# Two reorderings in a two-layer decoder kernel: SyncE's queue of state loads and stores, and tile 2's norm among the first tiles

### What is the reference?

```python
def trunk(x, gla_states, ...):              # two layers, plain residual adds
    for i in range(2):
        h = rmsnorm(x, norm_g[i])
        if i == 0:
            y, s = gla_mixer(h, gla_states[0], ...)       # layer 0
        else:
            y, vrows = cmlp_mixer(h, ...)                 # layer 1
        x = x + y
    return rmsnorm(x, norm_final), s, vrows

def gla_mixer(h, s0, w_in, w_a_up, b_a_up, g_onorm, w_out):
    q, k, v, gate, a_low = split(h @ w_in)                # 512, 512, 1024, 1024, 16 columns
    log_a = log_sigmoid(a_low @ w_a_up + b_a_up) / 16
    o, s_new = gla_chunked(q, k, v, log_a, s0)            # S_t = diag(a_t) S_{t-1} + k_t^T v_t ; o_t = q_t S_t
    o = rmsnorm(o, g_onorm) * silu(gate)
    return o @ w_out, s_new
```

### Which lines change?

Three things are edited. (1) On SP, a turn of the loop now runs `keep_x1(s-2)`, `load_S(u+3)` (the state load whose slot was stored in the turn before, as second), `load_x(s+3)`, `store_S(u)`, `store_S(u+1)`, `load_S(u+4)`, with u = 2(s-5) the turn's first unit. Number and content of the transfers stay. (2) In the beginning, tile 2's sum on PE stands ahead of tile 1's v and gate-up instead of behind them, `norm_rs(2)` on ACT ahead of the copy of tile 1's v, `norm_h(2)` on DVE ahead of the cast of piece 4, and PE's 10 filler matmuls ahead of tile 2's `gla_alow` are gone. (3) The bank string is another one, 100 digits long.

```diff
-BANKS = "012345670123546071235460721354607215346072154307643062715347015346234720156034721635407243516702317062435170246327056143714563207514326031476520152760"
+BANKS = "0123456701235460127546301725463017542630175462013620371542610542637261705430261753246017624531072150"
@@ gla_alow (PE)
             if t == 0:
                 pe.wait_ge(alow_cast, 1)
-            elif t == 2:
-                keep_busy(ps, 10)
             wait_h(pe, t)
@@ PE
         gla_alow(1)
+        ones_direct(2)
         gla_v(1, 0)
         gla_gate_up(1)
-        ones_direct(2)
         gla_alow(2)
@@ SP
         for s in range(5, NT):
             keep_x1(s - 2)
+            u = 2 * (s - S0)
+            if S0 < s < S1 and u - 1 + NSB < 16:
+                load_S(u - 1 + NSB)
             if s + 3 < NT:
                 load_x(s + 3)
             else:
                 load_x1(s + 4 - NT)
             if S0 <= s < S1:
-                for bq in (2 * (s - S0), 2 * (s - S0) + 1):
-                    store_S(bq)
-                    if bq + NSB < 16:
-                        load_S(bq + NSB)
+                store_S(u)
+                store_S(u + 1)
+                if u + NSB < 16:
+                    load_S(u + NSB)
@@ ACT
         gla_softplus(0)
+        norm_rs(2)
         gla_v(1, 0)
-        norm_rs(2)
         cast_A(5)
@@ DVE
         gla_alow(1)
+        norm_h(2)
         cast_A(4)
-        norm_h(2)
         cast_A(6)
```

### What did one profiled run look like?

One profiled execution on the slowest core, in us unless ns is written; L12 is line 12 of the kernel. 1 busy time (PEld: TensorE's weight loads), 2 busy tenths in 40 slices (PEclk: granted clock), 3 DMA queues, 4 the chain that ended last, 5 costly groups with the idle time before them and its releaser, 6 DMA issues.

```text
span 599.3 us, 20213 instructions; the slowest of 8 cores (593.6 to 599.3 us)
## 1 busy us (share of the span) xinstructions
PE 579.4 (97%) x7478; PEld 462.5 (77%) x7478; DVE 429.4 (72%) x958; ACT 337.7 (56%) x683; POOL 214.2 (36%) x240
## 2 busy tenths in 40 slices
PE   6899999999999999899999999999999999999995
PEld 4446887766777666777777888888888888888885
DVE  3575687778777777577557987777777777777764
ACT  3487573886666757574656344444444444444442
POOL 1002501421333123321444245444444444544432
PEclk9799999999999999999999999999999999999998
DMA  8989904557756767735556830111121111211011
GB/s 234 338 241 322 192 10 139 169 158 185 222 146 180 185 177 189 252 126 102 117 110 135 177 143 36 42 68 71 65 77 69 68 69 59 80 68 68 33 72 72
DMA packets 26433, 78.85 MB, mean 132 GB/s; under 512 B 2977, under 2 KB 5665, under 8 KB 26338
## 3 DMA queue, kind: packets, MB, share of 16 engines
q1 hardware_dynamic: 18864, 66.60, 33.5%
q0 software_dynamic: 6784, 10.49, 11.9%
q10 hardware_dynamic: 690, 0.48, 0.3%
HBM read 61.30 MB, written 26.74 MB: 147 GB/s over the span
## 4 chain that ended last, share of the span: by engine, by line
PE 67%; DMA 25%; issue 2%; SPq 2%; DVE 2%; ACT 1%; DVEq 0%; ACTq 0%
PE ps L461 40%; PE ps L454 20%; DMA sts<-main 13%; DMA x_kept<-main 9%; DMA main<-w_gla 2%; PE ps L694 1%; DMA main<-x 1%; PE ps L519 1%; SPq L909 1%; PE ps L593 1%; PE ps L603 1%; SPq L875 1%; PE ps L725 1%; PE ps L611 1%; PE ps L596 1%
## 5 line engine op out<-in xcount | busy, mean ns | idle before, releaser
L461 PE MATMUL ps<-main 128*128 128x128 bf16 x5440 | 319.2, 219 | 0.2
L461 PEld LDWEIGHTS ps<-main 128*128 128x128 bf16 x5440 | 309.5, 98 | 5.5 <-issue 0.8
L454 PE MATMUL ps<-main 128*128 128x512 bf16 x816 | 189.9, 382 | 2.9 <-DVE main L1287 1.6
L454 PEld LDWEIGHTS ps<-main 128*128 128x128 bf16 x816 | 76.5, 98 | 88.3 <-issue 7.5
L1132 ACT ACT_TABLE_LOAD x16 | 20.5, 1283 | 118.9 <-DVE main L1508 118.9
L1771 POOL TENSOR_TENSOR main<-main 128x1024 bf16<-128x1024 f32 x13 | 30.8, 2366 | 153.1 <-ACT main L1029 153.1
L1798 POOL TENSOR_TENSOR main<-main 128x512 f32<-128x512 f32 x15 | 19.1, 1273 | 104.8 <-ACT main L1148 104.8
L1083 ACT ACTIVATE main<-ps 128x256 bf16<-128x256 f32 x64 | 23.7, 386 | 44.7 <-PE ps L596 44.7
L1019 ACT ACTIVATE main<-main 128x1024 f32<-128x1024 f32 x34 | 35.7, 1050 | 18.0 <-DMA main<-x 18.0
L1793 POOL TENSOR_TENSOR main<-main 128x512 bf16<-128x512 f32 x33 | 42.1, 1279 | 10.5 <-DVE main L1557 4.3
L1761 POOL TENSOR_TENSOR main<-main 128x512 f32<-128x512 f32 x30 | 38.0, 1268 | 21.1 <-ACT main L1019 21.1
(11 more groups left out here) (144 smaller groups left out, 782.8 us busy)
## 6 DMA issues: line engine op xcount, KB each, us to landing
main<-w_gla SPq DMA_DIRECT2D x24, 512.0 KB, 11.2
main<-x SPq DMA_DIRECT2D x17, 512.0 KB, 5.8
main<-st SPq DMA_DIRECT2D x16, 512.0 KB, 4.9
x_kept<-main SPq DMA_DIRECT2D x16, 512.0 KB, 6.3
sts<-main SPq DMA_DIRECT2D x16, 512.0 KB, 6.4
main<-w_cmlp POOLq DMA_DIRECT2D x32, 256.0 KB, 7.3
main<-x_kept SPq DMA_DIRECT2D x16, 512.0 KB, 4.3
y<-main SPq DMA_DIRECT2D x15, 512.0 KB, 2.9
```

Source lines behind the costliest of these rows:

```text
L454: done = pe.matmul(ps[:, 0:512], lhsT=hT[:, kt, :], rhs=w3[:, kt, c0:c0 + 512], start=(kt == 0), stop=(kt == 7))
L461: done = pe.matmul(ps[:, col(r)], lhsT=w3[:, kt, c0 + r * 128:c0 + r * 128 + 128], rhs=hT[:, kt, :], start=(kt == 0), stop=(kt == 7))
```

### How long did it take before?

| | |
|---|---|
| three runs | 599.06, 599.71, 601.72 us; median 599.71 |
| profiled execution | 601.02 us; its slowest core (3) has a span of 599.3 us, so 1.7 us lie around the span |
| spans of the eight cores | 593.6 to 599.3 us; cores 0 to 7: 595.0, 596.6, 593.6, 599.3, 595.9, 597.0, 595.6, 595.4 |
| PE busy, core 3 | 579.4 us, 97% of the span |
| DVE, ACT, POOL busy | 72%, 56%, 36% |
| mean granted TensorE clock | 0.991 to 0.995 on all cores |
| SP's waits for a store of states to land | 73.1 us in 12 waits |
| SP's waits for a kept tile to land, ahead of an x load | 62.2 us in 11 waits |

### Did it help?

The kernel now needs 0.63% less time.

The changed kernel took **596.73 us** (median), the kernel before 599.80 beside it: a ratio of 0.9937, 95% interval 0.9911 to 0.9962; the two medians by themselves give 0.9949. In some executions the cores of one die ran at a lower granted clock (one of the kernel before had 676.28 us here); ratios leave these out, medians of times do not. The forecast was 596.4. Measured again with later experiments, the changed kernel had 597.0 us and a ratio of 0.9932 (0.9910 to 0.9955). The profiled execution has 596.89 us.

What follows compares the result with a forecast made beforehand. PE's own work bounds the kernel. Core 3: 599.3-3.45-1.75+0.1=594.2; core 5, then slowest: 597.0-2.2+0.1=594.9; plus 1.7 around the span, less 0.2 toward the median: 596.4 us, range 594.6 to 599.2.

Steps and rivals of the forecast that it cites:

- faster by over 0.5%: Outcome class for the whole kernel: a time under 596.7 us, given a chance of 0.53.
- SP: 3.45 us on core 3: State loop: SP's new order stops its queue falling behind, removing 3.45 us on core 3, nothing on core 5.
- rival (a): State loop: SP stays late, x load still waiting for the kept tile; 599.3 us, some 598.3 in a median run; chance 0.10.
- The beginning: 1.75 and 2.2 us: Start of the kernel: tile 2's earlier sum and norm gain 1.75 us on core 3, 2.2 us on core 5.
- The two terms: The state loop's gain (3.45 us, core 3) and the beginning's (1.75 us core 3, 2.2 us core 5), summed per core.
- The weights and POOL: 0.1 us: Tile 4's sum: PE may wait for POOL's adds behind weight loads, up to 0.6 us; 0.1 us loss taken.
- rival (b): Beginning: its gain is lost to the weights or POOL's adds, core 5 stays at 597.0; 598.7 us; chance 0.12.
- The banks: 0 taken, 0 to 0.5 as bound: Outputs of tile 5: their bank is emptied by ACT's copy for unit 1, margin 0.25 us; cost 0 to 0.5, taken 0.
- rival (c): Beginning: without filler the clock falls; 599.8 us for a 6.8 us stretch, 598.1 for half as long; chance 0.06.
- gains nothing by itself: Ahead of tile 2's first matmul: the filler's 1.25 us lay inside the old wait, so dropping it alone gains nothing.
- Rival (d): State loop: state loads land late and ACT waits for them; 603 us if in four turns; chance 0.03.
- 0.45 and 0.07: Chances for the whole kernel: 0.45 both gains hold with a time under 596.7 us, 0.07 a still better time.

Runs made afterwards that it cites:

- the two filler runs: Kernel before without its 10 filler matmuls: 602.82 us, ratio 1.0013; changed kernel with ACT's old order and the filler put back: 599.85 us, ratio 0.9977.

### Why the prediction came out as it did

**The time** was forecast at 596.4 and came at 596.73, in the range. The gain of 0.63% is in the case "faster by over 0.5%", though its interval begins at 0.38% and the two medians alone give 0.51%. That the total came so close is in part luck: SP's order alone gave 0.46% where 0.25% was expected, the beginning added less to it than forecast, and losses came that had been priced at nothing. On core 3 the difference of 4.7 us is made up thus: 3.46 us in the last two turns and 2.13 in the beginning; against it 0.35 in the first turn and 0.7 behind the last mixing matmuls (L692, 576.44 to the end now; 581.75 to the end before), a part that differs by 0.7 to 1.0 us between the cores of either kernel. Some 0.2 are left.

**SP: 3.45 us on core 3.** The size held, 3.46, and alone it is worth 0.46%. The working did not. I summed one kept tile's trip at 5.30 us and one store's at 7.92. Kept tiles now take 9.4 us, the landing that I had set aside as one of the crowded start; by my own sum, 19.0, the queue would still have been late. It isn't, since the second trip is as good as gone: 5.8 us in 8 waits. The load into the first store's slot stands behind the second store, which waits for DVE's second update, and by then the first has landed. Two errors, 4 us up and nearly 8 down, did no harm because PE's 18.38 us bound the turn either way. This also answers rival (a): the long landings came, and cost nothing in these turns.

**The beginning: 1.75 and 2.2 us.** Core 3 gained 2.13: tile 2's squares were done at 19.13 in this execution, so the sum began at 19.57 rather than at 19.95, and the rest followed as worked out. Core 5 gained 1.73, not 2.2. The squares came 0.43 us later than before and PE waited 0.97 us for them, but the sum began at 20.13, close to the 19.98 assumed. The step that failed is that the norm would still end last: DVE's multiplication ended at 26.14 (24.91 + 1.23), but the v half behind the sum ran mostly at half clock, and PE itself was not ready before 26.68. I had priced the half clock for the sum but not for the work that moved behind it. On this core full clock came back between 25 and 26 us (0.69 granted) instead of between 24 and 25 (0.88 before). Had it come back as before, PE would have been ready at about 26.1 by an estimate from core 3's v half and gate-up (2.1 us at full clock), and tile 2 would have begun close to the forecast. Why it came back later was not tested. That ACT's order costs nothing was right; reversed, it costs the whole gain of the beginning.

**The two terms were added as if independent.** The beginning alone gave 0.07%, and in that trace the late turns lost what PE had gained. On core 5, where the turns were hardly late, the sum is fair. Where the queue is late, it sets the time of the last turns, and what PE gains ahead of it is waited away; that it was so in the median execution is likely, but not shown.

**The weights and POOL: 0.1 us.** It was 0. POOL's adds for tile 4 end 3.6 us earlier than in the earlier trace rows, more than PE's gain:

```profile
60.41 0.46 POOL L1767 TENSOR_TENSOR main<-main 128x128 f32<-128x128 f32 x1 [0.20 <-POOL main L1764]
```

So the weights follow the earlier casts, and rival (b) fell. On core 6 some 0.85 us are lost a little later, between tiles 4 and 5 (31.6 us instead of 30.7), with PE waiting for a bank or for DVE; core 4 of the run with the filler put back shows the same 31.6. No experiment was made on that, and its cause is open.

**The banks: 0 taken, 0 to 0.5 as bound.** This term was mis-sized: 0.2 to 0.35 us on the cores where x was in time, and more where it was late. The margin of 0.25 us was read from core 3 of the kernel before, in the one turn of the eight cores that a late x had already drawn out; I did not ask what makes the copy late.

**Missing altogether: the first turn's x.** I used the 9.59 us landing of the earlier trace rows for SP's queue only. The kept tile that takes so long there is the one ahead of tile 7's x, and where that x is late ACT hands it on. The variant with one load moved removes the wait on all eight cores; its ratio is 0.07% lower, about 0.4 us, which the intervals do not resolve.

**The clock, rival (c).** In the changed kernel no half clock comes behind tile 2's first matmul, as forecast: only 0.28 to 0.45 us of idle time are left on seven cores, none on core 5. The sentence that dropping the filler "gains nothing by itself" was too mild: in the old order it cost 1.7 us between tiles 2 and 3 on three cores of eight, and in the new order leaving it in makes tile 2 some 0.8 us later. The Trainium skill's rule (TensorE: Matmul & The Clock Gate, Part 1), that activity is what releases the throttle, is borne out by the two filler runs. The filler is needless here since the change puts real work, the v half and the gate-up, into the wait that it used to fill; with ACT's order put back, which opens the wait again, the clock was lost on two cores.

**Rival (d)** did not come: state loads take 9.8 us instead of 4.8, but on none of the eight cores does ACT wait for one. One slip in the chances: 0.45 and 0.07 make 0.52, not 0.53; nothing hangs on it.

### What carries over to other kernels?

In an in-order queue of transfers, count the trips that are waited for, not the transfers: reorder so that a wait falls where the transfer waited for has had other issues in front of it, and let the rest overlap even if each lands later. Take out a queue that falls behind before tuning what comes ahead of it, because a late queue can eat the head start. When an order is tightened, ask of each buffer and bank who empties it and how late that engine can be, and fill a matmul engine's wait with real work before dropping the filler that stood there.

### What did the runs show of the hardware that was not expected?

Idle stretches of 2.40 us took the granted clock on three cores of eight, and 2.66 us on two of eight; 1.30 to 1.57 us took it on none of 24. The cores that lost it had the same idle time as those that didn't, and no run shows what set them apart. On core 3 of the kernel without filler PE ran on from 26.78 at full clock, fell to half only between 28 and 29 us, while it was busy all the time, and had its clock back by 32. In that trace, then, the idle stretch lies ahead of the row in which the fall shows, by more than a microsecond. And in the loop the state loads and kept tiles took 1.6 to 2 times as long to land after the change, while the queue that issues them stopped being late: a landing time by itself does not tell whether the queue keeps up.
